# Pairs of experts of different groups, whose scatters add into one DRAM row per token

**Profiler page.** One profiled execution on the slowest core, in us unless ns is written; L12 is line 12 of the kernel. 1 busy time (PEld: TensorE's weight loads), 2 busy tenths in 40 slices (PEclk: granted clock), 3 DMA queues, 4 the chain that ended last, 5 costly groups with the idle time before them and its releaser, 6 DMA issues.

```text
span 777.2 us, 8676 instructions
## 1 busy us (share of the span) xinstructions
PE 632.1 (81%) x3370; PEld 331.2 (43%) x3370; DVE 341.9 (44%) x854; ACT 159.5 (21%) x336; POOL 88.6 (11%) x112
## 2 busy tenths in 40 slices
PE   2569999999999868877999955999876777777880
PEld 2147777765345325655544325344322222233320
DVE  1269837474647697732463454111111111112178
ACT  3341210212111762222010130111111111111030
POOL 5000000110000020402000002111111111000153
PEclk9769999999999988868999985899999999999995
DMA  8990203039465369149841174799999999999733
GB/s 227 402 386 25 109 0 109 2 130 414 185 272 217 116 162 345 37 126 360 330 118 47 49 235 136 249 414 414 413 414 412 414 414 415 412 414 412 279 133 121
DMA packets 55595, 191.82 MB, mean 247 GB/s; under 512 B 7784, under 2 KB 12764, under 8 KB 47838
## 3 DMA queue, kind: packets, MB, share of 16 engines
q1 hardware_dynamic: 39894, 164.95, 54.6%
q10 hardware_dynamic: 10024, 15.31, 6.4%
q0 software_dynamic: 5632, 10.96, 4.9%
HBM read 176.83 MB, written 21.41 MB: 255 GB/s over the span
## 4 chain that ended last, share of the span: by engine, by line
SPq 21%; PE 20%; DVE 6%; DMA 5%; issue 2%; ACT 1%; ACTq 1%; POOL 1%; POOLq 0%; DVEq 0%
SPq L382 21%; PE ps L1682 19%; DVE sb L987 3%; DMA sb<-in_moe_w_down 2%; DMA sb<-y_rows 1%; DVE sb L1550 1%; DMA y_rows<-sb 1%; PE ps L1748 1%; POOL sb L584 1%; DMA sb<-h_rows,sb 1%; DVE sb L1325 0%; ACTq L854 0%; ACTq L849 0%; SPq L449 0%; PE ps L2204 0%
## 5 line engine op out<-in xcount | busy, mean ns | idle before, releaser
L1682 PE MATMUL ps<-sb 128*64 128x512 f32 (+11 forms) x2986 | 577.4, 476 | 81.6 <-DMA sb<-in_moe_w_up 31.1
L1682 PEld LDWEIGHTS ps<-sb 128*128 128x128 f32 (+5 forms) x2986 | 283.7, 159 | 351.5 <-issue 250.2
L987 DVE TENSOR_TENSOR sb<-sb 128x16 f32<-128x16 f32 (+18 forms) x372 | 159.2, 473 | 58.5 <-PE ps L1682 20.7
L987 DVE TENSOR_TENSOR sb<-ps,sb 128x256 f32<-128x256 f32 (+7 forms) x74 | 34.9, 492 | 185.3 <-ACT sb L935 146.4
L1632 DVE TENSOR_SCALAR sb<-ps,sb 128x512 f32<-128x512 f32 x15 | 11.3, 751 | 63.6 <-PE ps L1682 63.6
L1748 PE MATMUL ps<-sb 128*128 128x128 f32 (+1 forms) x208 | 31.6, 303 | 9.3 <-DMA sb<-h_rows,sb 5.2
L579 POOL DMA_INDIRECT y_rows<-sb x15 | 15.1, 1006 | 207.7 <-DVE sb L1632 207.7
L1748 PEld LDWEIGHTS ps<-sb 128*128 128x128 f32 (+1 forms) x208 | 27.2, 197 | 27.2 <-issue 17.6
L935 ACT ACTIVATE sb<-ps 128x256 f32<-128x256 f32 x16 | 6.2, 385 | 138.8 <-PE ps L1682 138.8
L987 DVE TENSOR_TENSOR sb<-sb,ps 128x512 f32<-128x512 f32 (+1 forms) x40 | 17.3, 484 | 28.7 <-PE ps L1682 28.7
L947 ACT ACTIVATE sb<-ps,sb 128x512 f32<-128x512 f32 x16 | 11.0, 688 | 66.1 <-PE ps L1682 66.1
(11 more groups left out here) (228 smaller groups left out, 309.3 us busy)
## 6 DMA issues: line engine op xcount, KB each, us to landing
sb<-in_moe_w_gate SPq DMA_DIRECT2D x64, 512.0 KB, 14.4
sb<-in_moe_w_up SPq DMA_DIRECT2D x64, 512.0 KB, 16.0
sb<-in_moe_w_down SPq DMA_DIRECT2D x32, 1024.0 KB, 16.3
sb<-in_w_ada SPq DMA_DIRECT2D x12, 2048.0 KB, 9.0
sb<-in_w_in SPq DMA_DIRECT2D x5, 2048.0 KB, 19.5
sb<-in_w_ada_final SPq DMA_DIRECT2D x4, 2048.0 KB, 7.7
y_rows<-sb SPq DMA_DIRECT2D x2, 2304.0 KB, 18.1
sb<-in_w_out SPq DMA_DIRECT2D x2, 2048.0 KB, 23.8
```

Of the source, the lines that this page charges most:

```text
L987: return dve.tensor_tensor(out, x0, x1, op)
L1682: return pe.matmul(out, lhsT, rhs, start=start, stop=stop, skip_group_check=True)
```

**Old kernel.**

- measured time, median of 3 runs: 778.32 us (774.14 to 779.24)
- the profiled execution's own time: 778.98 us
- span of the profile: 777.2 us
- TensorE busy: 632.1 us (81%)
- VectorE busy: 341.9 us (44%)
- GpSimd busy: 88.6 us (11%)
- DMA moved: 191.82 MB, mean 247 GB/s
- expert weights, gate, up and down: 64, 64 and 32 transfers
- scatters to y_rows: 15, with 15.1 us of GpSimd
- GpSimd sums of the rows read back: 5, with 13.4 us

**Computes.**

```python
grp_onehot = jax.nn.one_hot(jnp.argmax(grp_logits, axis=-1), MOE_GROUPS, dtype=f32)
sel_logits = jnp.einsum('nge,ng->ne', exp_logits, grp_onehot)
top_val, top_idx = lax.top_k(sel_logits, MOE_TOP_K)            # 2 experts of the group
top_w = jax.nn.softmax(top_val, axis=-1) * grp_w[:, None]
...
for g in range(MOE_GROUPS):
    a = jnp.einsum('nd,edf->nef', xt, p['moe_w_gate'][g])      # 1024 -> 256
    b = jnp.einsum('nd,edf->nef', xt, p['moe_w_up'][g])
    act = jax.nn.silu(a) * b * combine[:, g, :, None]
    out = out + jnp.einsum('nef,efd->nd', act, p['moe_w_down'][g])
x = x + gate2 * out                                            # then the final norm
```

**Modification.** Expert n is paired with expert n + 16 instead of its neighbour, so that a pair holds experts of two groups and a token stands in a pair at most once. There is one DRAM row per token. Each scatter adds its rows to what stands there, goes by the same table of indices as the gather, and waits until the scatter before it has landed. One row per token is read back, GpSimd adds nothing, and the second table of indices and half of the zeros go.

```diff
@@ positions, tables and buffers
-        tokn = [at(take(TILES), TILES) for _ in range(2)]
+        tokn = at(take(TILES), TILES)
...
         ya = [at(D * t, D) for t in range(TILES)]
-        y1 = [at(D * (TILES + t), D) for t in range(TILES)]
...
-        rh = [v3(TB + TILES * PAIRS * (2 + 3 * k), TILES, 3, PAIRS) for k in range(2)]
-        gidx, sidx, wtab = (at(TB + 8 * TILES * PAIRS + PAIRS * k, PAIRS) for k in range(3))
+        rh = [v3(TB + TILES * PAIRS * (2 + 2 * k), TILES, 2, PAIRS) for k in range(2)]
+        gidx, wtab = (at(TB + 6 * TILES * PAIRS + PAIRS * k, PAIRS) for k in range(2))
...
-        y_dram = nc.dram_tensor("y_rows", [2 * NT, D], F32, kind="Internal").ap()
+        y_dram = nc.dram_tensor("y_rows", [NT, D], F32, kind="Internal").ap()
@@ SyncE: weights, zeros, read-back
-            def pair_piece(e0, k):
+            def pair_piece(n, k):
                 for b in range(2):
                     for u, src in enumerate((gsrc, usrc) if k % 3 < 2 else (dsrc,)):
-                        src = src[bass.ds(e0 + b, 1)].rearrange("o p n -> (o p) n")
+                        src = src[bass.ds(n + PAIRS * b, 1)].rearrange("o p n -> (o p) n")
...
-                                     zero.unsqueeze(1).to_broadcast([P, 2 * NT // P, 512])).then_inc(S["y_zero"], 16)
+                                     zero[0:NS, :].unsqueeze(1).to_broadcast([NS, NT // NS, 512])).then_inc(S["y_zero"], 16)
...
                     sp.dma_start(ya[t][0:r, :], y_dram[P * t:P * t + r, :]).then_inc(fin_in[t], 16)
-                    sp.dma_start(y1[t][0:r, :], y_dram[NT + P * t:NT + P * t + r, :]).then_inc(fin_in[t], 16)
@@ GpSimd
-                    pool.indirect_dma_start(out=y_dram, out_offset=at_rows(sidx[:, p_:p_ + 1]), in_=yb[p_ % 2], in_offset=None,
-                                            bounds_check=2 * NT - 1, oob_is_err=False).then_inc(S[f"ys{p_ % 2}"], 16)
-                for t in range(TILES):
-                    r = ROWS[t]
-                    pool.wait_ge(fin_in[t], 32)
-                    pool.tensor_tensor(ya[t][0:r, :], ya[t][0:r, :], y1[t][0:r, :], ALU.add).then_inc(S["comb2"], 1)
+                    if p_ >= 1:
+                        pool.wait_ge(S[f"ys{(p_ - 1) % 2}"], 16 * ((p_ + 1) // 2))
+                    pool.indirect_dma_start(out=y_dram, out_offset=at_rows(gidx[:, p_:p_ + 1]), in_=yb[p_ % 2], in_offset=None,
+                                            bounds_check=NT - 1, oob_is_err=False, compute_op=ALU.add).then_inc(S[f"ys{p_ % 2}"], 16)
@@ VectorE: tables, then the end
-                oh = (comb, cb2)[k].rearrange("p t (n b) -> p t n b", b=2)
-                ins = tt(ph[k], oh[:, :, :, 0], oh[:, :, :, 1], ALU.add)
+                oh = (comb, cb2)[k]
+                ins = tt(ph[k], oh[:, :, 0:PAIRS], oh[:, :, PAIRS:], ALU.add)
...
-                for v_, val in enumerate((tokn[0], tokn[k], RT[f"w{k}"])):
+                for v_, val in enumerate((tokn, RT[f"w{k}"])):
...
                 def gated_rows(t):
-                    dve.wait_ge(S["comb2"], t + 1)
+                    dve.wait_ge(fin_in[t], 16)
                     tt(ya[t], ya[t], g2b[:, 0, :], ALU.mult).then_inc(S["gated"], 1)
@@ TensorE
-                    ins = mm(ps[5][:, 0:3 * PAIRS], hot[k][t][0:r, :], rh[k][0:r, t].rearrange("p a b -> p (a b)"),
+                    ins = mm(ps[5][:, 0:2 * PAIRS], hot[k][t][0:r, :], rh[k][0:r, t].rearrange("p a b -> p (a b)"),
...
                         pe.wait_ge(S["x3"], 1)
-                        pe.wait_ge(S["comb2"], TILES)
+                        pe.wait_ge(fin_in[PT], 16)
```

More of the change, by code:

```diff
@@ L319, in decoder_step @@
             "lg_mm", "rt_exp", "rt_exp2", "acc_zero",
-            "gu_mm", "g_sig", "act_ready", "at_mm", "at_out", "y_mm", "y_acc", "gs_mul", "flag", "hot", "tab_mm", "tabs", "gu_half", "lg_read", "rank_mm", "SM_ready", "before", "xg0", "xg1", "xt_mm", "xt_act", "xt_dve", "xg2", "xg3", "ys0", "ys1", "yb_act", "yb_dve", "comb2", "xg_init",
+            "gu_mm", "g_sig", "act_ready", "at_mm", "at_out", "y_mm", "y_acc", "gs_mul", "flag", "hot", "tab_mm", "tabs", "gu_half", "lg_read", "rank_mm", "SM_ready", "before", "xg0", "xg1", "xt_mm", "xt_act", "xt_dve", "xg2", "xg3", "ys0", "ys1", "yb_act", "yb_dve", "xg_init",
             "x3", "y_ready", "y_pool", "normed", "y_zero", "written")}
@@ L406, in _ @@
                     for j in range(2):
-                        sp.dma_start(y_dram[:, 512 * j:512 * j + 512].rearrange("(k p) n -> p k n", p=P),
-                                     zero.unsqueeze(1).to_broadcast([P, 2 * NT // P, 512])).then_inc(S["y_zero"], 16)
+                        sp.dma_start(y_dram[:, 512 * j:512 * j + 512].rearrange("(k p) n -> p k n", p=NS),
+                                     zero[0:NS, :].unsqueeze(1).to_broadcast([NS, NT // NS, 512])).then_inc(S["y_zero"], 16)
                 if n == GLU_PIECE + 2:
@@ L411, in _ @@
                     sp.wait_ge(S["mix_tr"], TILES)
-                    pair_piece(2, 4)
-                    pair_piece(2, 5)
+                    pair_piece(1, 4)
+                    pair_piece(1, 5)
             for k in (2, 3, 0, 1):
                 sp.wait_ge(*used_up(last_in_slot[k]))
-                pair_piece(2 * (k // 3), k)
+                pair_piece(k // 3, k)
             sp.wait_ge(S["ada_out"], 20)
@@ L433, in _ @@
                             sp.wait_ge(S["gu_mm"], used)
-                        pair_piece(i * 4 + 2 * (k // 3), k)
+                        pair_piece(i * 2 + k // 3, k)
             with sp.Else():
@@ L438, in _ @@
                     sp.wait_ge(S["gu_half"], n - 1)
-                    pair_piece(2 * n, k0)
+                    pair_piece(n, k0)
                     sp.wait_ge(S["gu_mm"], n - 1)
-                    pair_piece(2 * n, k0 + 1)
+                    pair_piece(n, k0 + 1)
                     sp.wait_ge(S["y_mm"], n - 1)
-                    pair_piece(2 * n, k0 + 2)
+                    pair_piece(n, k0 + 2)
                 sp.wait_ge(S["y_mm"], PAIRS - 1)
@@ L528, in _ @@
             rki = rk.rearrange("p t e -> p (t e)").bitcast(I32)
[L529 to L532, removed]
+            step(pool.iota(rki[:, 0:TILES], pattern=[[P, TILES]], base=-NOWHERE, channel_multiplier=1))
+            step(pool.tensor_copy(tokn, rki[:, 0:TILES]))
+            step(pool.iota(rki[:, 0:E].rearrange("p (b n) -> p b n", b=2), pattern=[[CAP, 2], [0, PAIRS]], base=0, channel_multiplier=0))
             step(pool.tensor_copy(odd64, rki[:, 0:E]))
@@ L570, in _ @@
                     gather(n_)
-                pool.wait_ge(S["tabs"], 2)
                 pool.wait_ge(S["y_zero"], 32)
@@ L939, in _ @@
                 turned(1)
-                act.wait_ge(S["tabs"], 3)
+                act.wait_ge(S["tabs"], 2)
                 for p_ in range(PAIRS):
@@ L1512, in _ @@
             dve.wait_ge(S["tab_mm"], 1)
-            for v_, dst in enumerate((gidx, sidx)):
-                dve.tensor_scalar(dst.bitcast(U32), ps[5][:, PAIRS * v_:PAIRS * (v_ + 1)], float(NOWHERE), None, ALU.add)\
-                    .then_inc(S["tabs"], 1)
+            dve.tensor_scalar(gidx.bitcast(U32), ps[5][:, 0:PAIRS], float(NOWHERE), None, ALU.add).then_inc(S["tabs"], 1)
             dve.tensor_scalar(flagf, ps[5][:, PAIRS - 1:PAIRS], float(NOWHERE), None, ALU.add)
-            dve.tensor_copy(wtab, ps[5][:, 2 * PAIRS:3 * PAIRS]).then_inc(S["tabs"], 1)
+            dve.tensor_copy(wtab, ps[5][:, PAIRS:2 * PAIRS]).then_inc(S["tabs"], 1)
             def final_gains():
@@ L1562, in _ @@
                 dve.wait_ge(S["xg_init"], 1)
-                dve.wait_ge(S["tabs"], 3)
+                dve.wait_ge(S["tabs"], 2)
                 dve.memset(at(MAIN + TILES * D, TILES * D), 0.0).then_inc(S["acc_zero"], 1)
@@ L1586, in _ @@
                         dve.wait_ge(S["y_mm"], base + (k + 1))
-                        w = comb[0:r, t, :][:, bass.ds(i * 4 + k // TILES, 1)]
+                        w = comb[0:r, t, :][:, bass.ds(i * 2 + (k // TILES // 2 + PAIRS * (k // TILES % 2)), 1)]
                         for j in range(2):
@@ L2117, in _ @@
             pe.wait_ge(S["flag"], 1)
-            pe.wait_ge(S["tabs"], 3)
+            pe.wait_ge(S["tabs"], 2)
             def gu_weights(k0, b, c):
```

**Forecast.** The DMA engines were taken to bound the expert loop. From 778.3 us, 11.3 us more for adding scatters and 4.0 us less at the end gave 785.6, called 785 us; range 773 to 797 us.

**After the run.** Slower: a run takes 2.1% more time than it did.

The changed kernel took 793.69 us (median; 788.68 to 795.69) against 778.78 us before in the same comparison (774.14 to 779.87). The ratio is 1.021, with an interval of 1.016 to 1.026: slower by about 15 us. The profiled execution took 792.13 us, its span is 790.4 us.

A forecast was written before the change was run, and what follows sets the result against it.

The forecast's parts named there:

- the upper end: Slower case in the expert loop: an adding row occupies the engines three times a plain one, 22.6 us more, 797 us.
- the DMA engines bound the expert loop: Expert loop: DMA engines always busy at 414 GB/s, so extra scatter work delays the last weights; 17.1 us per pair.
- an adding scatter costs like one more transfer: Scatters beside weights: the add fetches its row too, priced as another indirect transfer, 14 x 0.81 = 11.3 us more.
- the change leaves the weights alone: Weight loads in the expert loop: taken as untouched by the change, with no term in the sum.
- the end gains 4.0 us: After the last weights: no 2.3 us TensorE wait for GpSimd, and 1.7 us from its last eight matmuls, 4.0 us less.
- the 1.7 us: TensorE's last eight matmuls at the end: 5.33 us, 1.7 more than at the first's 0.45 us each, counted as gain.
- waiting for the scatter before costs nothing: Scatters in the expert loop: the new wait is free, as the scatter before was issued a pair earlier.

The follow-up runs named there:

- the far weights alone: Kernel before with only the weight loads changed to experts n and n + 16, rows and weighting still those of neighbours: 779.88 us against 775.98, ratio 1.003.

**Why the prediction was right in its direction and low in its size.**

It forecast 785 us with a range of 773 to 797; the kernel took 793.7 us against 778.8 us before, 2.1% more. It held within 1% for a little likelier (46%) than slower by more (42%), and the second came true. That the time fell inside the range is in part luck: the upper end stood for adds at three times a plain transfer, 22.6 us, while the adds took about 15 us and a cost that was not in the sum took 4 us more.

**The main cause is the add of the scatters.** Put alone into the kernel before it cost 16.4 us (793.17 against 776.77 us); taken out of the changed kernel, with the sums of the two choices left out, it gave the time of before back (776.24 us). Both ways it lengthened the stretch from the first gather to TensorE's last wait for weights by 14.4 and 15.1 us.

**That the DMA engines bound the expert loop: right.** They were busy 0.98 of the stretch from the first gather to TensorE's last wait for weights, which is called the loop here, before and after; what an added piece of DMA work took came out as longer pairs, 19.0 instead of 17.1 us where a gather rides beside them.

**That an adding scatter costs like one more transfer: right in kind, short in size.** The forecast was 0.81 us for each of 14, 11.3 us. The indirect queue alone did grow by that: with the add alone by 10.9 us, 0.78 us each, at the same packets and bytes. What was left out is the other queue, in which the weights took 3.6 us longer (about 1.1 us of it for 0.46 MB more): with the add alone each add cost 1.03 us of the loop, and in the changed kernel 1.08 us. A second plain scatter of the same rows showed that this is not a trait of adding: each cost 1.3 us of the loop for 0.77 us in its queue, more than an add. Why the weights' packets slow down is not shown. The Trainium skill, page "DMA: Bandwidth & Descriptors", section "Rules for kernel authors", has it that an accumulate reads its destination and writes it later. The trace agrees as far as it goes, with 12.5 us more engine time for 15 scatters of almost unchanged counted bytes; it does not show the read itself.

**That the change leaves the weights alone: here a term was missing.** The bytes are the same, and the forecast put the new pairs at nothing, but pairing experts n and n + 16 by itself cost 6.8 us (783.57 against 776.77 us; 3.7 to 9.7 us by its interval). In the profiled executions it lengthened the loop by 4.2 us, and the changed kernel without its add kept 4.0 us of that. Whether the cause is where the weights lie or which rows are moved together stays open: with only the weights of experts 16 apart loaded the kernel before took 3.9 us more in the medians, with an interval that holds no change, and 1.3 us more in the loop; with only the weights of neighbours put back the changed kernel was still 14.9 us above the kernel before in the medians, and its loop was no shorter (269.2 against 267.7 us). That leans to the rows, without proof.

**That the end gains 4.0 us: right.** From TensorE's last wait for weights to VectorE's last multiplication by the gate it went from 29.27 to 25.36 us, 3.9 us less, with the add and without it. The 13.4 us of GpSimd's sums and the five reads were mostly hidden behind the last pair's matmuls; only a wait of 2.32 us and the slower matmuls after it (5.33 instead of 3.72 us, at a granted clock of 0.69 instead of 1.00) stood on the path. The forecast took the 1.7 us from the trace without a reason, and they are not there in every execution: with the far weights alone the wait was 1.83 us and the eight matmuls took 3.76.

**That waiting for the scatter before costs nothing: right.** GpSimd's waits ahead of the scatters ended with VectorE's rows, 217.0 us in 15 waits, none of them with a scatter's landing. An adding scatter landed at most 10.6 us after its issue, and the next one was issued 12.8 us later or more.

The forecast's terms put right, by the loops of the profiles: 15.1 us for the adds and 4.0 us for the pairs, less 3.9 us at the end, is 15.2 us; measured were 14.9 us. The first two split the loop's growth of 19.1 us by one run, so that they add up to it proves nothing; measured singly in the kernel before they are 14.4 and 4.2 us, 18.6 together. The medians add up less well: 16.4 us for the add and 6.8 for the pairs, less 3.9, is 19.3 us.

**What to carry to other kernels.**

Moving a sum from an idle engine into a DMA that adds was a loss here, where the DMA engines set the pace: the adds took engine time, though the byte counts do not show it. Price an extra transfer in a saturated stretch by running one extra plain transfer there, not by its queue's share: here the loop paid 1.3 us for 0.77 us of queue. And work taken away at the end of a kernel gains only what the last chain lost to it, 3.9 us here for 13.4 us of GpSimd's work.

**What the hardware showed that was not expected.**

Issuing an adding scatter kept GpSimd for 1586 ns instead of 1006 ns (mean of 15, in the costliest groups). That is not seen to cost anything here, as GpSimd waited for VectorE's rows before every scatter. Before, then after:

```profile
L579 POOL DMA_INDIRECT y_rows<-sb x15 | 15.1, 1006 | 207.7 <-DVE sb L1632 207.7
...
L577 POOL DMA_INDIRECT y_rows<-sb x15 | 23.8, 1586 | 217.0 <-DVE sb L1624 217.0
```

TensorE's clock fell inside the loop, which it had not done in the same stretch of the kernel before. Two stretches of 4 us of the changed kernel (stretch, length, busy time of TensorE, its weight loads, VectorE, ScalarE and GpSimd, granted clock, DMA share, GB/s):

```profile
573.50:577.50 4.00, 1.98 (x10) 0.60 (x8) 0.75 (x1) 0.69 (x1) 0.88 (x1) 0.94 1.04 421
577.50:581.50 4.00, 4.00 (x14) 1.45 (x12) 0.00 (x0) 0.00 (x0) 1.76 (x2) 0.63 1.02 414
```

TensorE was busy for 1.98 of 4.00 us, and in the next 4 us the granted clock was 0.63 on average, that is between its two levels of 1.2 and 2.4 GHz for part of the time each. Over the five pairs from 576.62 to 671.86 us it was 0.89, against 1.00 over five pairs of the kernel before. No run priced this by itself; the DMA engines stayed full (1.02) in that stretch.
